# Hybrid layer: heads paired in the attention, a twentieth weight place, sums begun in PSUM by ScalarE, five banks for the first units

## What was changed

- Attention: two heads are taken as a pair. Their score products read partitions 0 to 63 and 64 to 127 and write to two PSUM banks; their value products write to partitions 0 to 63 and 64 to 127 of one bank. The order on ScalarE follows.
- The attention's values (`sv`) are computed token by token, instead of by feature and then transposed.
- The eight columns for beta and decay are multiplied in float32, four blocks of the contraction side by side in groups of 32 columns, and summed with a small product.
- The first units rotate over five banks; a table gives every unit's bank.
- The recurrence's convolution (units 14 and 15) is done by VectorE straight from PSUM between the levels of the inverse; it was done from SBUF at the beginning of the attention.
- The weights have 20 places; the new one lies over constants and small weights that have been used by then. Several of the first loads are issued at other events.
- The sums that the experts add to are begun by ScalarE from `x1` into PSUM; VectorE then scales and shifts in PSUM.
- The output product of the first half does all its high products and then all its low ones; the last unit's low part is made by VectorE instead of GpSimd. The first gate's sigmoid is split in two. Filler matmuls before the router's mask go from 16 to 12.

```diff
-PLACES = 19
+PLACES = 20
...
+        CONV = (0, 1, 2, 3, 4, 5, 14, 15)
+        UNIT_BANKS = {0: (0, None), 1: (1, None), 2: (2, None), 3: (5, None), 4: (0, 0), 5: (1, 1), 6: (2, 2),
+                      7: (7, None), 8: (0, 4), 9: (1, 5), 10: (2, 6),
+                      22: (0, 20), 23: (1, 21), 24: (0, 22), 25: (6, None), 26: (7, None), 27: (1, 23),
+                      28: (6, 25), 29: (7, 26), 30: (0, 24), 31: (1, 27), 32: (0, 30), 33: (1, 31)}
+        def unit_bank(u):
+            return UNIT_BANKS[u][0] if u in UNIT_BANKS else (u + 1) % 3
+        def unit_in_bank_ahead(u):
+            return UNIT_BANKS[u][1] if u in UNIT_BANKS else u - 3
+        def z_bank(h):
+            return 2 + 2 * (h // 2 % 2) + h % 2
...
# sync engine (DMA issues)
+                if n - RAW_SLOTS == n_dense.index(30):
+                    load_half(0)
...
-            load_half(0)
+            load_half(1)
             wait_used(sp, UP0 + 2)
             load_dense(OUT0 + 2)
             sp.wait_ge(S["merged_ready"], 2)
-            load_half(1)
+            load_half(2)
             sp.wait_ge(S["yc_ready"], 1)
-            load_half(2)
             load_half(3)
...
-            sp.wait_ge(S["x1T_psum"], MIXED)
-            sp.wait_ge(S["xhat_ready"], TC)
+            sp.wait_ge(S["pos_psum"], 1)
             load_half(17)
-            sp.wait_ge(S["used"], 1)
-            load_half(PLACES)
-            load_half(PLACES + 1)
-            sp.wait_ge(S["seeded"], 2 * TC)
+            sp.wait_ge(S["sums_begun"], TC)
             load_half(18)
-            for k in range(PLACES + 2, HALVES - 2):
+            sp.wait_ge(S["x1_split"], TC)
+            load_half(19)
+            for k in range(PLACES, HALVES - 2):
...
# GpSimd
-            for n in range(10, N_DENSE):
+            for n in range(10, N_DENSE - 1):
                 split_lo(n)
-                if n == 13:
+                if n == 12:
                     pool.wait_ge(S["at_ready"], TC)
                     gather_right(0)
+                elif n == 13:
                     gather_right(1)
...
# ScalarE, behind the router's counts
+            for c in range(TC):
+                step(nc.scalar.activation(flat(ps[:, 2 * c:2 * c + 2, :]), x1[:, c], ACT.Identity,
+                                          scale=rstd2[:, c:c + 1], bias=nmr[:, c:c + 1]), "sums_begun")
...
# TensorE
-            pe.wait_ge(S["ba_split"], 1)
-            for k in range(KD):
-                for n, (a, b) in enumerate(((ba_hi, xh), (ba_hi, xl), (ba_lo, xh))):
-                    last = mm(ps[0:8, 7, 0:T], a[:, k, :], b[:, k, :], start=(k == 0 and n == 0),
-                              stop=(k == KD - 1 and n == 2))
+            for k0 in range(0, KD, 4):
+                for x in (xh, xl):
+                    for a in range(4):
+                        last = mm(ps[32 * a:32 * a + 32, 7, 0:T], w_ba[:, k0 + a, :],
+                                  x[:, k0 + a, :].bitcast(F32), start=(k0 == 0 and x is xh),
+                                  stop=(k0 == KD - 4 and x is xl), skip_group_check=True)
...
-            for c in range(TC):
-                for j in range(4):
-                    last = tr(heads(3 + c)[:, j, :], raw["sv"][:, j, c * P:(c + 1) * P])
-            last.then_inc(S["sv_psum"], 1)
...
+            def scores(m):
+                if m == 0:
+                    wait_left(pe, 19)
+                if m >= 2:
+                    pe.wait_ge(S["r_min"], 2 * m - 2)
+                pair = (2 * m, 2 * m + 1)
+                kt, qt = ([raw[n][SB_D * a:SB_D * a + SB_D, m, :] for a in range(2)] for n in ("sk", "sq"))
+                for a, h in enumerate(pair):
+                    mm(bank(z_bank(h))[:, 0:T], kt[a][:, 0:P], qt[a], start=True, stop=True, skip_group_check=True)
+                for a, h in enumerate(pair):
+                    mm(bank(z_bank(h))[:, T:T + P], kt[a][:, P:T], qt[a][:, P:T], start=False, stop=True,
+                       skip_group_check=True).then_inc(S["z_psum"], 1)
+            def rows_of_pair(m):
+                pe.wait_ge(S["att_ready"], 2 * m + 2)
+                yb = [ps[SB_D * a:SB_D * a + SB_D, 6 + m // 2, m % 2 * T:m % 2 * T + T] for a in range(2)]
+                for a, h in pair:
+                    mm(yb[a], vS[:, 0, h * SB_D:(h + 1) * SB_D], att[:, h, 0:T], start=True, stop=False, ...)
+                for a, h in pair:
+                    last = mm(yb[a][:, P:T], vS[:, 1, h * SB_D:(h + 1) * SB_D], att[:, h, T:T + P], ...)
+            for m in range(SB_H // 2):
+                scores(m)
+                if m:
+                    remainders(2 * m - 2)
+                for u in TURN_UNITS[2 * m]:
+                    run_unit(u)
+                if m >= 2:
+                    if m == 2:
+                        wait_left(pe, 29)
+                    rows_of_pair(m - 2)
+                if m:
+                    remainders(2 * m - 1)
+                for u in TURN_UNITS[2 * m + 1]:
+                    run_unit(u)
+            remainders(SB_H - 2)
+            remainders(SB_H - 1)
+            rows_of_pair(2)
+            up_product_dense(0)
+            rows_of_pair(3).then_inc(S["yb_psum"], 1)
...
+            for n in range(2):
+                for c in range(TC):
+                    out_hi_products(0, c, n)
+            for n in range(2):
+                for c in range(TC):
+                    last = out_lo_products(0, c, n)
...
-            keep_running(16, (7, 1, 2, 3))
+            keep_running(12, (7, 1, 2, 3), ones_r[:], bc(strict_r[:], 1, 4))
...
# VectorE
+                if n in (2, 3):                  # between the levels of the inverse
+                    conv_unit(12 + n, (0,))
...
+                if n in (2, 3):
+                    conv_unit(12 + n, (1,))
...
-                for c in ((0, 1), (2, 3))[k] if k < 2 else ():
-                    dve.wait_ge(S["unit_read"], 18 - CONV_UNITS)
-                    last = conv(xc[:, c, :], raw["lx"][:, c, :], C_LW + c, 4,
-                                cols[:, C_LCB + c:C_LCB + c + 1])
...
+            dve.wait_ge(S["hi_ready"], N_DENSE)
+            tt(lo_place(N_DENSE - 1), raw_unit(N_DENSE - 1), hi_place(N_DENSE - 1).bitcast(F32), ALU.subtract
+               ).then_inc(S["lo_last"], 1)
...
-                by_feature = xhat_k[:, c].rearrange("p k d -> p d k")
+                dve.wait_ge(S["sums_begun"], c + 1)
                 for n in range(2):
                     part = slice(n * 512, (n + 1) * 512)
-                    last = stt(bank(2 * c + n).rearrange("p (d k) -> p d k", k=KD),
-                               by_feature[:, n * 512 // KD:(n + 1) * 512 // KD, :], ALPHA,
-                               ln_g_row[:, part].rearrange("p (d k) -> p d k", k=KD), ALU.mult, ALU.mult)
+                    last = stt(bank(2 * c + n), bank(2 * c + n), ALPHA, ln_g_row[:, part], ALU.mult, ALU.mult)
```

More of the change, by code:

```diff
@@ L172, in hybrid_layer @@
         past_bias = sb("past_bias", [P, 3, P])
+        rows = sb("rows", [P, P])
+        cols = sb("cols", [P, P])
+        w_ba = sb("w_ba", [P, KD, 32])
+        w_rt = sb("w_rt", [P, KD, N_EXP])
+        tinyT = sb("tinyT", [P, T])
+        assert here() - strict_at == 4 * UNIT
+        late_home = again("late_home", [P, UNIT], strict_at, F32)
         levels_at = here()
@@ L184, in hybrid_layer @@
         before = sb("before", [P, PER_GROUP, PER_GROUP])
[L185 to L190, removed]
+        ba_sum = sb("ba_sum", [P, 8])
         eps = sb("eps", [P, 2])
@@ L356, in unit, with read_no, wait_left @@
                 return name, gates, col // P + first, n
-            return name, raw[name], first, n
+            return name, vS if name == "sv" else raw[name], first, n
         N_ALL = N_UNIT + 4
-        CONV_UNITS = 6
+        CONV = (0, 1, 2, 3, 4, 5, 14, 15)
+        def read_no(u):
+            return u + 1 - len([v for v in CONV if v <= u])
+        def wait_left(eng, u):
+            if u in CONV:
+                eng.wait_ge(S["conv_done"], CONV.index(u) + 1)
+            else:
+                eng.wait_ge(S["unit_read"], read_no(u))
         w_up = [w_up_dn, w_up_sb, w_up_lru]
@@ L872, in _ @@
                     step(nc.scalar.activation(flat(la), lrf, ACT.Exp))
[L873 to L881, removed]
+                for u in TURN_UNITS[2 * m + 1]:
+                    read_unit(u)
+            for h in (SB_H - 2, SB_H - 1):
+                attend(h)
             step(nc.scalar.activation(lq, lrf, ACT.Tanh), "lru_a")
@@ L889, in _, with gate_sigmoid @@
             step(nc.scalar.activation(far, far, ACT.Sqrt, scale=-1.0), "lru_b")
-            def gate_sigmoid(n):
-                part = flat(gates)[:, n * 8 * T:(n + 1) * 8 * T]
+            def gate_sigmoid(n, halves=(0, 1)):
+                part = flat(gates)[:, (n * 8 + 4 * halves[0]) * T:(n * 8 + 4 * halves[-1] + 4) * T]
                 step(nc.scalar.activation(part, part, ACT.Sigmoid), "gates_ready")
-            gate_sigmoid(0)
+            gate_sigmoid(0, (0,))
```

(101 more changed lines are left out.)

176 lines of the change are left out of this document (68 added, 108 removed).

## What the kernel has to compute

```python
proj = x @ w_in
(dn_q, dn_k, dn_v, dn_z, dn_b, dn_a, sb_q, sb_k, sb_v, lru_x, lru_y) = jnp.split(proj, IN_SPLITS, axis=-1)
qkv = jax.nn.silu(causal_depthwise_conv(jnp.concatenate([dn_q, dn_k, dn_v], axis=-1), dn_conv_w))
...
o_a = gated_delta_rule(q, k, v, g, beta)
y_a = gated_rms_norm(o_a, dn_z.reshape(B, T, DN_HEADS, DN_DV), dn_norm_w).reshape(B, T, DN_V)
y_b = stick_breaking_attention(sb_q..., sb_k..., sb_v...).reshape(B, T, SB_W)      # 8 heads of 64
xc = causal_depthwise_conv(lru_x, lru_conv_w) + lru_conv_b
y_c = jax.nn.gelu(lru_y) * rg_lru(xc, lru_w_a, lru_b_a, lru_w_x, lru_b_x, lru_lambda)
gates = jax.nn.sigmoid((x @ w_merge + b_merge).astype(jnp.float32)).reshape(B, T, N_BRANCH, D)
merged = (gates[:, :, 0] * (y_a @ w_up_dn) + gates[:, :, 1] * (y_b @ w_up_sb)
          + gates[:, :, 2] * (y_c @ w_up_lru)).astype(x.dtype)
m = merged @ w_out
x = layer_norm(alpha * x + m, ln1_g, ln1_b)
f = grouped_moe(x, w_router, b_router, moe_w1, moe_w3, moe_w2)
out = layer_norm(alpha * x + f, ln2_g, ln2_b)
```

## Baseline

| quantity | value |
|---|---|
| median time of 3 runs | 550.95 us (550.09 to 551.26) |
| time of the profiled execution | 552.48 us |
| span of the profiled execution | 550.8 us |
| TensorE busy | 526.4 us (96%) |
| VectorE, ScalarE, GpSimd busy | 222.7, 219.0, 222.3 us (40% each) |
| HBM read | 146.19 MB |
| mean granted TensorE clock | 0.996 |

### One profiled run, no edit

One profiled execution on the slowest core, in us unless ns is written; L12 is line 12 of the kernel. 1 busy time (PEld: TensorE's weight loads), 2 busy tenths in 40 slices (PEclk: granted clock), 3 DMA queues, 4 the chain that ended last, 5 costly groups with the idle time before them and its releaser, 6 DMA issues.

```text
span 550.8 us, 8604 instructions
## 1 busy us (share of the span) xinstructions
PE 526.4 (96%) x3501; PEld 385.7 (70%) x3501; DVE 222.7 (40%) x392; ACT 219.0 (40%) x274; POOL 222.3 (40%) x198
## 2 busy tenths in 40 slices
PE   8999999999999999999998989999999999999895
PEld 7999979899999988988996874335344543454234
DVE  3699526333212992344864467202120211031106
ACT  4443692433456638679973153102010201020103
POOL 9386698757545975546799300000000000000001
PEclk9999999999999999999998999999999999999999
DMA  9764544524423443242999965999999999999992
GB/s 280 222 198 130 176 127 126 154 78 153 151 81 115 165 132 122 79 154 80 365 406 421 404 255 201 426 421 421 419 421 422 421 422 419 421 422 421 421 394 88
DMA packets 56685, 147.80 MB, mean 268 GB/s; under 512 B 6349, under 2 KB 37190, under 8 KB 44614
## 3 DMA queue, kind: packets, MB, share of 16 engines
q1 hardware_dynamic: 55360, 146.93, 70.3%
q10 hardware_dynamic: 1286, 0.32, 0.3%
HBM read 146.19 MB, written 1.05 MB: 267 GB/s over the span
## 4 chain that ended last, share of the span: by engine, by line
PE 65%; POOL 6%; DMA 5%; DVE 4%; ACT 3%; issue 2%; DVEq 0%; SPq 0%; ACTq 0%; POOLq 0%
PE ps L1419 27%; PE ps L1032 14%; PE ps L1043 6%; DMA ring<-in_moe_w_dram 5%; POOL w_lo L652 4%; PE ps L1386 3%; PE ps L1444 2%; PE ps L1343 2%; PE ps L1000 2%; POOL out_lo L652 2%; PE ps L1352 1%; ACT w_hi L697 1%; PE ps L1203 1%; PE ps L1282 1%; DVE qk L1718 1%
## 5 line engine op out<-in xcount | busy, mean ns | idle before, releaser
L652 POOL TENSOR_TENSOR w_lo<-ring,w_hi 128x512 fp32r<-128x512 f32 x136 | 178.8, 1347 | 86.0 <-ACT w_hi L697 85.7
L1032 PE MATMUL ps<-xh,w_hi 128*128 128x256 f32 x464 | 116.5, 291 | 2.0 <-DVE vc L1540 1.1
L1032 PE MATMUL ps<-xl,w_hi 128*128 128x256 f32 x464 | 112.8, 283 | 0.0
L685 POOL TENSOR_TENSOR ring<-ring 128x512 f32<-128x512 f32 x2 | 2.6, 1280 | 236.6 <-ACT ring L990 236.6
L1032 PEld LDWEIGHTS ps<-xh,w_hi 128*128 128x128 f32 x464 | 88.6, 191 | 4.7 <-DVE vc L1540 1.3
L1032 PEld LDWEIGHTS ps<-xl,w_hi 128*128 128x128 f32 x464 | 88.8, 191 | 0.5 <-issue 0.5
L1419 PE MATMUL ps<-ring,qk 128*64 128x512 f32 x320 | 84.9, 594 | 3.0 <-DMA dn<-in_moe_w_dram 1.3
L697 ACT ACTIVATE w_hi<-ring 128x2048 fp32r<-128x2048 f32 x35 | 67.0, 1914 | 24.0 <-PE ps L1043 17.7
L1043 PE MATMUL ps<-xh,w_lo 128*128 128x256 f32 x480 | 64.7, 285 | 0.0
L1419 PEld LDWEIGHTS ps<-ring,qk 128*64 128x64 f32 x320 | 27.0, 137 | 51.8 <-issue 50.8
L1043 PEld LDWEIGHTS ps<-xh,w_lo 128*128 128x128 f32 x480 | 60.2, 192 | 0.5 <-POOL w_lo L652 0.2
(11 more groups left out here) (336 smaller groups left out, 886.7 us busy)
## 6 DMA issues: line engine op xcount, KB each, us to landing
ring<-in_moe_w_dram SPq DMA_DIRECT2D x60, 1024.0 KB, 21.0
dn<-in_moe_w_dram SPq DMA_DIRECT2D x20, 1024.0 KB, 23.0
ring<-in_w_in_dram SPq DMA_DIRECT2D x17, 1024.0 KB, 5.8
ring<-in_w_merge_dram SPq DMA_DIRECT2D x12, 1024.0 KB, 5.3
tmp<-in_moe_w_dram SPq DMA_DIRECT2D x10, 1024.0 KB, 22.3
xin<-in_moe_w_dram SPq DMA_DIRECT2D x4, 1024.0 KB, 22.9
ring<-in_w_up_dn_dram SPq DMA_DIRECT2D x2, 1024.0 KB, 4.9
ring<-in_w_up_sb_dram SPq DMA_DIRECT2D x2, 1024.0 KB, 5.0
```

The lines of the kernel that those rows point to most:

```text
L652: last = nc.gpsimd.tensor_tensor(lo_place(n)[:, part], raw_unit(n)[:, part], hi_place(n)[:, part].bitcast(F32), ALU.subtract)
L1032: mm(dst[j], wh[:, k, o:o + P], rhs[:, k, :], start=(k == 0 and rhs is x_hi and j % 2 == 0), stop=False, skip_group_check=True)
```

## A guess before measuring

TensorE, busy 96% of the span, was taken to bound the kernel. Gains of 6.6 + 2.5 + 3.2 + 4 = 16.3 us, less 3 us taken back, gave 538 us, range 531 to 546 us.

## Measured

The kernel now needs 3.4% less time.

The changed kernel takes 532.27 us (532.06 to 532.71, 4 runs), against 551.11 us (550.09 to 551.93) for the kernel before on the same chip: 18.8 us less, a ratio of 0.966 with a 95% interval of 0.9642 to 0.9678. The profiled spans are 550.8 and 531.0 us, 19.8 us apart. TensorE's busy time fell from 526.4 to 515.6 us, by 10.8 us, and its idle time from 24.4 to 15.4 us, by 9.0 us.

The account below looks back on a forecast made before the run.

Parts of the forecast that it names:

- Attention, 6.6 us: In the attention, paired heads' score and value products run side by side on array halves, saving 6.6 of 13.2 us.
- Thin products and transposes, 2.5 us: Beta and decay products packed by four save 1.5 us, and dropping eight transposes of the values saves 1.0 us.
- Five banks, 1.1 us: In the first units, five PSUM banks remove TensorE's 1.1 us wait for the convolution.
- The output product, 2.1 us: The reordered output product, with the last split on VectorE, removes TensorE's 2.1 us wait for GpSimd.
- Experts, 4 us: In the experts' stretch, one more 1 MB home loaded ahead (2.6 us) and earlier last first loads save 4 us.
- Taken back, 3 us: ScalarE, VectorE and GpSimd, feeding the attention and low parts, shrink less than TensorE; new waits return 3 us.
- The slower ending: Two heads' logarithms and masks stall TensorE 5 us in each of four attention turns; near 555 us, slower chance 0.07.

## Looking back

### Why the forecast came out right, and which of its terms were off

The time fell by 18.8 us, from 551.1 to 532.3 us; forecast were 538 us, with 531 to 546 us as the range. The main cause is that TensorE, which was busy 96% of the span before, got less to do and fewer waits: its busy time fell by 10.8 us and its idle time by 9.0 us. The largest single part is the attention's pairing. It holds by experiment: with full-array products put between the two heads in three of four pairs, the kernel took 537.8 us, 5.5 us more in the median, with no new wait and 6.1 us more busy time of TensorE in the attention and the up-products. The next is the supply of the experts' weights: with two loads issued as late as before the kernel took 537.7 us, 5.4 us more.

- **Attention, 6.6 us: right.** The step was that two heads on different halves of the array run side by side. A pair's scores take 0.85 us and its value products 0.80 us, as one head's did, so four times each is saved, 6.6 us. The stretch from the first scores to the first output product gained 8.6 us, of which 6.5 us are busy time. Of the rest, 0.6 us is a wait for a low part in the up-products that shrank from 1.1 to 0.5 us, and about 1.2 us is a wait ahead of the recurrence's gate product, where TensorE stood from 203.62 to 204.78 us, while VectorE finished the convolution at 204.7 us. That convolution now runs between the levels of the inverse, where it fits: VectorE does 27.6 us of work instead of 16.9 us in a stretch that kept its 59.5 us.
- **Thin products and transposes, 2.5 us: too large.** The step was that eight transposes go and 24 thin products are packed by four. The thin products went from 2.8 us (16.30 to 19.12 us) to 1.9 us (15.61 to 17.47 us). The stretch with the transposes gained 0.8 us. Together 1.8 us, and the small sum product behind them costs about 0.2 us more than the transposes it replaces. This was read from the traces and not run by itself.
- **Five banks, 1.1 us: mis-sized both ways.** The step was that more PSUM banks for the first units remove a wait for a convolution. Two waits for convolutions went, 2.0 us together, not one; but right behind them TensorE now waits 1.0 us for GpSimd's low part and 0.8 us for ScalarE. With the banks put back to three, the kernel took 533.0 us, 0.7 us more, within reach of the runs' spread. The new waits don't come in every execution: in the profile of the kernel with products put between the heads, which has the five banks too, the 1.0 us wait is missing.
- **The output product, 2.1 us: under-sized.** The step was that all high products ahead of all low ones, with the last low part made by VectorE, remove a wait for GpSimd. From the first output product to the router 2.7 us were gained, because the removed wait had also cost clock: behind it, at 299 to 301 us, the granted clock was 0.50. With the old order alone put back the kernel took 538.7 us, 6.4 us more. That is more than the order saved against the kernel before: TensorE waits 4.1 us there, and then runs 5 us at a granted clock of 0.50. The pairing is not the reason, as GpSimd begins these low parts 3.2 us ahead of the first output product with and without it. The reason is the other half of the step, the last low part on VectorE, whose price the forecast put at nothing: while VectorE subtracts from 282.34 to 285.00 us, one of GpSimd's parts takes 3.34 us, where the median is 1.29 us. With the old order these 2.05 us stand in the wait, 4.1 instead of 2.1 us. The new order hides them there, but GpSimd, which has no pause up to its last part, stays late, and TensorE waits 1.1 us for that part, until 291.29 us; 2.05 us earlier it would, by estimate, have been ready in time.
- **Experts, 4 us: nearly right, and for the smaller of two reasons.** The step was that one more 1 MB home, loaded ahead, and earlier loads remove waits for weights. The stretch gained 4.8 us (206.3 to 201.5 us), and its waits for weights, 3.9 us, are gone. I put the home first, at 2.6 us. Without the home, but with the early loads, 2.0 us come back; with the home, but the last two loads late, the stretch takes 206.4 us, all that it took before. It is the early issue that carries the gain, and the home rides on it.
- **Taken back, 3 us: about right as a sum, but not where I put it.** The step was that part of the gain returns as new waits for the engines that feed the attention and the low parts. New waits are 1.0 us for a GpSimd low part in the units, 1.1 us for one in the output product (already taken off its 2.7 us), and 0.8 us for ScalarE. Ahead of the first expert product 1.2 us were lost, 4.1 us in all: TensorE waited 1.9 us for the router's mask and then ran 3 us at half clock. No wait came back in the attention's turns, where I had feared it.

Some gains were not in the sum at all: the waits of 1.4 us for GpSimd's copy ahead of the levels and of 0.9 us for the normalised keys went too, the attention gave 2.0 us beyond the pairing, and 0.9 us came at the start, which varies. They make up most of the difference between 538 and 532 us. So the largest term was right in its mechanism, but the sum was too small, and the time ended only 1.3 us above the lower end of the range. There was some luck in that: without the 1.2 us lost ahead of the first expert product and the 1.0 us wait in the units, neither of which shows in every profile, it would by estimate have been near 530 us, below the range.

The slower ending, 5 us of stall in each of four turns, did not come: in the whole attention and the up-products TensorE is idle for 0.5 us of 99.7 us.

The 1.2 us lost ahead of the first expert product are the clock's, and not the price of 12 filler products ahead of the mask instead of 16. The kernel with products put between the heads has the same 12 fillers and the same wait of 1.9 us, but there the granted clock stayed at 1.00, and from the first router product to the first expert product it took 17.3 us, as the kernel before did with 16 fillers and a wait of 1.0 us; the changed kernel took 18.5 us. What stays open is why the clock fell in the one and not in the other: it also fell with three banks, behind the same wait, and with two loads late it fell during the fillers.

### What to carry to other kernels

Products that use half of the array's rows or columns should stand next to their partner of the other half, with no full-array product between; the order inside the pair was free here. When work moves from one engine to another, look at what it does to its neighbours: a subtraction moved to VectorE made one GpSimd part 2 us longer, and the new order of the output product kept about half of that from TensorE. So the two together earned 2.7 us against the kernel before, but undoing the order alone cost 6.4 us. And where a stretch lives on prefetched weights, the last loads ahead of it must go out before it begins: here a new home was worth 2 us with early loads and nothing with late ones.

### What the runs showed of the hardware

- In the trace, the program's order did not hold between two heads on different halves of the array: with the order long, short, long, short in the program, both long products still ran together ahead of the short ones, in 0.86 us for the pair. A full-array product between them, 1.06 us long (208.44 to 209.50 us), did keep them apart.
- A wait of 1.9 us was followed by half clock in the changed kernel. The wait's length alone does not decide it: the same wait of 1.9 us in the kernel with products put between the heads (314.7 to 316.6 us) was followed by a granted clock of 1.00, and so was the 1.0 us wait at the same place of the kernel before. The table by stretch of the changed kernel, first the wait, then what followed:

```profile
309.70:311.60 1.90, 0.00 (x0) 0.00 (x0) 1.60 (x9) 1.81 (x2) 0.00 (x0) 1.00 1.01 427
...
312.50:313.50 1.00, 1.00 (x5) 0.42 (x3) 0.93 (x4) 0.96 (x3) 0.00 (x0) 0.64 0.97 246
313.50:314.50 1.00, 1.00 (x6) 1.00 (x6) 0.90 (x4) 0.97 (x2) 0.00 (x0) 0.50 0.71 180
...
316.50:317.50 1.00, 1.00 (x11) 1.00 (x10) 0.97 (x3) 0.00 (x0) 0.00 (x0) 1.00 0.91 213
```

  The clock fell behind the idle time here, and the work that had just begun paid: 6 instructions in 1 us (from 313.50 us) where 11 fit at full clock (from 316.50 us). In the kernel with the old order of the output product it fell within the wait, to a mean of 0.78 from 282.50 to 286.00 us with no matmul in flight. The granted clock was 1.00 or 0.50, 2.4 or 1.2 GHz, apart from slices that hold both. The Trainium skill, in "TensorE: Matmul & The Clock Gate", section "Part 1: The HAM clock gate (the "warmup" mystery)", knows the same two states, 2.4 and 1.2 GHz; the trace agrees, with 1.00 and 0.50.
- A GpSimd subtraction that takes 1.29 us took 3.34 us while VectorE subtracted two operands from SBUF for 2.66 us. In all seven profiles with this subtraction on VectorE one of GpSimd's eight parts is that long (3.31 to 3.36 us); in the kernel before, which has it on GpSimd, the longest is 1.31 us. The Trainium skill, in "GPSIMD Engine Reference", section "1. Specifications", says that GpSimd shares its SBUF interfaces with VectorE and contends with instructions that have two SBUF inputs; the trace agrees, with those 3.34 us.
